# Three TensorE visits of a recurrence pair joined to their neighbours in a hybrid attention and RWKV-7 layer

## The edit

The low-rank products for decay and rate (ZA) are done in the visit of the scores (S), which is now SZ. The head sum for the bonus (BO) follows the transposes of the probabilities (PTR) in one visit, PB. Probabilities times values (PV) precede the intra-chunk products (LM) in one visit, PL; their result goes to PSUM bank 3 in place of bank 7. VectorE computes the bonus values (bv) ahead of the attention residue (atl). The warm-up ahead of LM is dropped, and LM no longer waits for ath. A pair has 21 visits in place of 24, and 53.3 shares in place of 56.8.

```diff
-VISITS = (("S", 1.0), ("ZA", 1.5), ("KG", 8.0), ("PTR", 3.0), ("PV", 2.0), ("BO", 3.0), ("LM", 4.0), ("XT", 3.5),
+VISITS = (("SZ", 2.0), ("KG", 8.0), ("PB", 4.0), ("PL", 5.0), ("XT", 3.5),
...
-        s += ["at", "rt", "pc", "btE", "btO", "ktE", "ktO", "atl", "bv"]
+        s += ["at", "rt", "pc", "btE", "btO", "ktE", "ktO", "bv", "atl"]
...
-    s = ["s", "vt", "z", "a", "kn", "g", "ptr", "pv", "bo"]
+    s = ["s", "vt", "z", "a", "kn", "g", "ptr", "bo", "pv"]
...
-                yield pr.t("ZA")
                 pe.wait_ge(lor, 2 * (b + 1))
                 low_rank("z", 6, slice(0, 64), 0, 12)
                 low_rank("a", 7, slice(64, 128), 0, 12)
...
-                yield pr.t("PTR")
+                yield pr.t("PB")
                 pe.wait_ge(V, pr.at("V", "pn"))
                 for c in pr.chs:
                     for j in range(4):
...
-                yield pr.t("PV")
-                pe.wait_ge(A, pr.at("A", f"ptr{pr.chs[-1]}"))
-                for c in pr.chs:
-                    for kv in range(2):
-                        r = half_rows(kv)
-                        out = PS[r, 7, 256 * c:256 * c + 256].rearrange("p (a w) -> p a w", a=4)
-                        mm = pe.matmul(out, vtk[:, c, r], ptk[:, c, :, r], start=True, stop=True)
-                step("pv")
-                mm.then_inc(Tn, 1)
-
-                yield pr.t("BO")
                 pe.wait_ge(G, pr.at("G", "bo2"))
                 pe.wait_ge(V, pr.at("V", "n1"))
                 step("bo")
                 pe.matmul(PS[:, 5, 0:4 * W], mat[:, M_HEAD], flat(cc), start=True, stop=True).then_inc(Tn, 1)
 
-                yield pr.t("LM")
-                warm()
+                yield pr.t("PL")
+                pe.wait_ge(A, pr.at("A", f"ptr{pr.chs[-1]}"))
+                for c in pr.chs:
+                    for kv in range(2):
+                        r = half_rows(kv)
+                        out = PS[r, 3, 256 * c:256 * c + 256].rearrange("p (a w) -> p a w", a=4)
+                        mm = pe.matmul(out, vtk[:, c, r], ptk[:, c, :, r], start=True, stop=True)
+                step("pv")
+                mm.then_inc(Tn, 1)
+
                 pe.wait_ge(V, pr.at("V", "bv"))
-                pe.wait_ge(A, pr.at("A", "ath"))
...
                 yield pr.t("XT")
+                pe.wait_ge(V, pr.at("V", "ydO0"))
                 warm()
...
-                yield pr.t("PV", 0.8)
-                dve.wait_ge(A, pr.at("A", "ath"))
-                tt_("atl", atl[:, :, pr.c0:pr.c0 + W].rearrange("p a (c w) -> p a c w", c=n),
-                    PS[:, 7, 0:256 * n].rearrange("p (c a w) -> p a c w", c=n, a=4),
-                    ath[:, :, pr.c0:pr.c0 + W].rearrange("p a (c w) -> p a c w", c=n), ALU.subtract)
-                yield pr.t("BO", 0.4)
+                yield pr.t("PB", 0.5)
                 dve.wait_ge(Tn, pr.at("T", "bo"))
                 own("ktO")
                 tt_("bv", v4(kt), q4(5, W), xs(8), ALU.mult)
+                yield pr.t("PL", 0.35)
+                dve.wait_ge(A, pr.at("A", "ath"))
+                tt_("atl", atl[:, :, pr.c0:pr.c0 + W].rearrange("p a (c w) -> p a c w", c=n),
+                    PS[:, 3, 0:256 * n].rearrange("p (c a w) -> p a c w", c=n, a=4),
+                    ath[:, :, pr.c0:pr.c0 + W].rearrange("p a (c w) -> p a c w", c=n), ALU.subtract)
```

More of the change, by code:

```diff
@@ L708, in xsl @@
                     return rw[r, plane, pr.c0 + a:pr.c0 + (W if z is None else z)]
-                yield pr.t("S")
+                yield pr.t("SZ")
                 if prev:
@@ L755, in pair_steps @@
                 mm.then_inc(Tn, 1)
-                yield pr.t("PV")
+                pe.wait_ge(G, pr.at("G", "bo2"))
+                pe.wait_ge(V, pr.at("V", "n1"))
+                step("bo")
+                pe.matmul(PS[:, 5, 0:4 * W], mat[:, M_HEAD], flat(cc), start=True, stop=True).then_inc(Tn, 1)
+                yield pr.t("PL")
                 pe.wait_ge(A, pr.at("A", f"ptr{pr.chs[-1]}"))
@@ L1109, in go @@
                     act.activation(out, in_, func, **kw).then_inc(A, 1)
-                yield pr.t("S", 0.3)
+                yield pr.t("SZ", 0.3)
                 act.wait_ge(G, pr.at("G", "kk"))
                 go("ksq", v4(pp), v4(kk), ACT.Square)
-                yield pr.t("S", 0.5)
+                yield pr.t("SZ", 0.4)
                 act.wait_ge(Tn, pr.at("T", "vt"))
                 go("vt", vtk[:].rearrange("p c w -> p (c w)")[:, 0:128 * n], PS[:, 5, 0:128 * n], ACT.Copy)
-                yield pr.t("ZA", 0.3)
+                yield pr.t("SZ", 0.5)
                 if pr.before:
@@ L1145, in pair_steps @@
                 go("ip", v4(ip), v4(cc), ACT.Exp, scale=0.5 * EXPM05)
-                yield pr.t("PTR", 0.3)
+                yield pr.t("PB", 0.3)
                 act.wait_ge(Tn, pr.at("T", "ptr"))
@@ L1149, in pair_steps @@
                     go(f"ptr{c}", ptk[:, c].rearrange("p a w -> p (a w)"), PS[:, 3 + c, :], ACT.Copy)
-                yield pr.t("PV", 0.4)
+                yield pr.t("PL", 0.2)
                 act.wait_ge(Tn, pr.at("T", "pv"))
                 go("ath", ath[:, :, pr.c0:pr.c0 + W].rearrange("p a (c w) -> p a c w", c=n),
-                   PS[:, 7, 0:256 * n].rearrange("p (c a w) -> p a c w", c=n, a=4), ACT.Copy)
+                   PS[:, 3, 0:256 * n].rearrange("p (c a w) -> p a c w", c=n, a=4), ACT.Copy)
                 def flat2(t):
@@ L1276, in xs @@
                     return rw[:, first:first + 4, pr.c0:pr.c0 + W]
-                yield pr.t("S", 0.1)
+                yield pr.t("SZ", 0.1)
                 pool.wait_ge(Tn, pr.at("T", "s"))
@@ L1294, in pair_steps @@
                 tt_("bo2", v4(cc), v4(cc), v4(kt), ALU.mult)
-                yield pr.t("LM", 0.5)
+                yield pr.t("PL", 0.6)
                 for c in pr.chs:
@@ L1533, in c4 @@
                     return t.rearrange("p (c a) -> p c a", a=4)
-                yield pr.t("S", 0.4)
+                yield pr.t("SZ", 0.4)
                 dve.wait_ge(Tn, pr.at("T", "s"))
@@ L1614, in pair_steps @@
                 tt_("bv", v4(kt), q4(5, W), xs(8), ALU.mult)
+                yield pr.t("PL", 0.35)
[3 more added lines that the diff above has]
+                    ath[:, :, pr.c0:pr.c0 + W].rearrange("p a (c w) -> p a c w", c=n), ALU.subtract)
                 def q8(bank_, r=slice(0, 128), c0=0, width_=CH):
                     return PS[r, bank_, c0:c0 + 4 * width_].rearrange("p (a w) -> p a w", a=4)
-                yield pr.t("LM", 0.3)
+                yield pr.t("PL", 0.5)
                 for c in pr.chs:
```

## What the kernel has to compute

```python
s = jnp.einsum('bnqhgd,bnkhd->bnhgqk', qb, kband) * ATT_SCALE
p = sink_softmax(s, sinks.reshape(N_KV_HEADS, GQA_GROUP))
o = jnp.einsum('bnhgqk,bnkhd->bnqhgd', p.astype(v.dtype), vband)
...
w_log = -jax.nn.softplus(-(w0 + jnp.tanh(dw) @ w2)) - 0.5
decay = jnp.exp(-jnp.exp(w_log))
a = jax.nn.sigmoid(a0 + da @ a2)
g = jax.nn.sigmoid(dg) @ g2
...
bonus = jnp.sum(rh * kh * r_k, axis=-1, keepdims=True) * vh
out = (on + bonus.reshape(B, T, RWKV_WIDTH)) * g
```

## The kernel as it stood

| what | value |
|---|---|
| time, median of 3 runs | 3572.9 us |
| the profiled execution's own time | 3572.61 us |
| its span | 3570.7 us |
| TensorE matmuls busy | 3422.4 us, 96% |
| VectorE, ScalarE, GpSimd busy | 51%, 37%, 14% |
| mean granted TensorE clock | 0.989 |
| TensorE idle until the bonus values were there (DVE kt, ahead of L783) | 13.4 us in 7 waits |
| until the transposed probabilities were there (ACT ptk, ahead of L763) | 9.3 us in 4, longest 4.0 |
| until the values' transpose was copied (ACT vtk, ahead of L744) | 6.9 us in 5 |
| until the probabilities were there (DVE sm, ahead of L753) | 3.8 us in 6 |
| start to start of two neighbouring dense matmuls | 0.23 us |
| a warm-up of four matmuls in the first block (L705) | 0.61 us |

### Profiler output for the unedited kernel

The page is one execution under the profiler, slowest core; times in us unless marked ns, Lnnn a source line. Parts: engine busy times, 40 slices in busy tenths (PEclk is TensorE's granted clock), DMA queues, the critical chain, the costliest instruction groups (busy, mean ns, idle before and its releaser), DMA issues. The chain is left out here.

```text
span 3570.7 us, 66129 instructions
## 1 busy us (share of the span) xinstructions
PE 3422.4 (96%) x28123; PEld 2863.3 (80%) x28123; DVE 1815.9 (51%) x2863; ACT 1318.9 (37%) x2334; POOL 505.5 (14%) x413
## 2 busy tenths in 40 slices
PE   6999989998999999998999999999999999989998
PEld 4777778876777778886777787998777778989998
DVE  3454454437555455346456447335655554563344
ACT  3333333434434344344334334324433332332222
POOL 1021120003111012013012003002211211110000
PEclk9999999999999999999999999999999999999999
DMA  3211143221212244322122236232111123432222
GB/s 107 89 49 43 43 136 95 92 96 63 71 61 62 87 159 142 95 96 78 59 66 66 77 95 202 89 110 97 55 49 54 55 70 112 146 96 89 89 89 79
DMA packets 120819, 313.08 MB, mean 88 GB/s; under 512 B 17232, under 2 KB 21968, under 8 KB 120528
## 3 DMA queue, kind: packets, MB, share of 16 engines
q1 hardware_dynamic: 120528, 308.85, 27.1%
HBM read 282.80 MB, written 26.10 MB: 87 GB/s over the span
## 5 line engine op out<-in xcount | busy, mean ns | idle before, releaser
L660 PE MATMUL PS<-hh,wh 128*128 128x512 f32 (+1 forms) x3200 | 1071.4, 367 | 29.7 <-DVE xres L1405 7.8
L660 PE MATMUL PS<-hl,wh 128*128 128x512 f32 (+1 forms) x3200 | 1026.5, 353 | 0.0
L660 PE MATMUL PS<-hh,wl 128*128 128x512 f32 (+1 forms) x3200 | 1024.9, 353 | 0.0
L960 ACT ACTIVATE wh<-raw 128x512 fp32r<-128x512 f32 x944 | 593.0, 630 | 1165.6 <-PE PS L660 1125.9
L1325 DVE TENSOR_TENSOR wl<-raw,wh 128x512 fp32r<-128x512 f32 x944 | 687.0, 730 | 585.2 <-ACT wh L960 571.9
L660 PEld LDWEIGHTS PS<-hh,wh 128*128 128x128 f32 x3200 | 564.2, 189 | 144.2 <-issue 42.2
L660 PEld LDWEIGHTS PS<-hh,wl 128*128 128x128 f32 x3200 | 563.8, 189 | 83.8
L660 PEld LDWEIGHTS PS<-hl,wh 128*128 128x128 f32 x3200 | 565.7, 189 | 79.7 <-issue 9.1
L660 PE MATMUL PS<-fh,wh 128*128 128x512 f32 (+1 forms) x880 | 295.8, 369 | 18.9 <-POOL fl L1238 15.3
L1238 POOL TENSOR_TENSOR fl<-acc,fh 128x512 fp32r<-128x512 f32 (+1 forms) x88 | 116.3, 1321 | 1213.0 <-ACT fh L1024 1213.0
L660 PE MATMUL PS<-fl,wh 128*128 128x512 f32 (+1 forms) x880 | 282.8, 354 | 0.0
(11 more groups left out here) (236 smaller groups left out, 4236.2 us busy)
## 6 DMA issues: line engine op xcount, KB each, us to landing
raw<-w SPq DMA_DIRECT2D x384, 512.0 KB, 3.5
raw<-w SPq DMA_DIRECT2D x160, 256.0 KB, 2.8
gate_scratch<-gst SPq DMA_DIRECT2D x48, 256.0 KB, 2.0
gb<-gate_scratch SPq DMA_DIRECT2D x24, 512.0 KB, 4.7
xin<-x SPq DMA_DIRECT2D x32, 256.0 KB, 5.3
xres<-x SPq DMA_DIRECT2D x24, 256.0 KB, 3.8
y<-xres SPq DMA_DIRECT2D x24, 256.0 KB, 4.3
gate_scratch<-gst SPq DMA_DIRECT2D x16, 272.0 KB, 2.0
```

The costliest lines, as they stand in the source:

```text
L660: mm = pe.matmul(PS[:, bank(t) + f, 0:t.cols], wt[:, cols], mov[:, m, f * t.cols:f * t.cols + t.cols], start=(first and a == 0), stop=(n = ...
L960: act.activation(wh[h % 4][:], src, ACT.Copy).then_inc(hi_done, 1)
```

## On the chip

New time over old: 1.0021, so close to no change.

With the change the kernel takes 3582.8 us (median of 12 executions) against 3574.2 us for the kernel before in the same comparisons: ratio 1.0021, 95% interval 1.0012 to 1.0030. It is slower by about 0.2%; 3586 us had been forecast, in the range 3571 to 3601.

What follows compares the result with a forecast made beforehand. TensorE, busy for 96% of the span with a strictly in-order queue, was taken to bound the kernel. Switches -9, warm-up -2, new wait +25, half-speed matmuls +6, bonus-value waits -7: +13 us, 3586 us, likely range 3571 to 3601.

Steps and rivals of the forecast that it cites:

- The new wait in the bonus visit: At the joined bonus visit TensorE waits for GpSimd's second bonus product: 15 + 6 + 4 = 25 us added.
- The waits for the bonus values: TensorE's waits for the bonus values, 13.4 us, should shrink by 7, since these are computed ahead of the attention residue.
- The saved switches: Three visits fewer for each of 17 pairs save 0.19 us a visit, 9.7 us, less where visits already touched: 9.
- Half-speed matmuls after the waits: In the last block, idle stretches as long as the new waits bring half-speed matmuls after them: 6 us added.
- The rival: GpSimd's product arrives sooner, or its wait only replaces later ones, leaving saved switches and bonus waits: near 3560 us; faster 0.15.

## Review

### Why the prediction was right

The main cause of the slower time is the wait that the bonus join (the head sum of the bonus right behind the transposes of the probabilities, in one visit) puts into TensorE's in-order queue. TensorE stands idle for 34.2 us ahead of the head sum of the bonus until GpSimd has the second bonus product, where it had waited 0.2 us before. Three measured steps lead to the result. The bonus join alone, with all other visits in their old places, took the kernel from 3575.2 to 3604.2 us (+29.0). Adding the rest of the change, still in the old places (the other two joins, VectorE's new order, the dropped warm-up), brought it to 3590.4 us (-13.8). The change itself, which also moves the joined visits forward, takes 3582.8 us (-7.6 more). The sum is +7.6 us, against 8.7 us measured for the change in its own comparisons. Which part gave back how much of the 13.8 us was not tried.

That the wait is what makes the join dear is shown at fixed places: with all three joins in the old places and another operand for the head sum, so that TensorE's wait there goes from 42.0 to 2.5 us and the work stays (the bonus is then left out of the result), the kernel took 3565.2 us in place of 3590.4. The wait is not the whole of it, though. At the places of the change as made the same edit brought no gain, 3589.4 us in place of 3582.8: the intra-chunk products had been moved forward as well, and TensorE then waited 32.4 us for VectorE's bonus values. The wait can be saved only where that visit stands late enough.

Point by point:

- The new wait in the bonus visit. Forecast from the gap between the end of the transposes and the end of GpSimd's product: 3 us for each of 5 pairs in the last block, 0.7 us for 8 in the middle ones, and 5 us for each of 4 in the first, less 4 us for each of the old waits there for the copied probabilities; 25 us net. Measured: 9.6 us in the last block, 6.0 in the middle ones, 18.6 in the first, and net of the old waits there (9.3 and 0.2 us) 24.7 us. That the sum was met is luck: the last block gave 9.6 in place of 15, and the first 9.1 in place of 4, because the old waits had been put at 16 us where the table of before has 9.3 in all. The gap read from the rows was right for the old places: with the bonus join alone the five pairs of the last block waited 14.5 us, and the pair that had been read as 3.8 waited 3.93. In the change that pair waited 1.66 us; its norm visit had a larger share, and TensorE had already waited 1.49 us in it for the copied transpose of the values, 0.33 before. How much each of the two took back was not tried.
- The waits for the bonus values. Forecast: 7 us less of 13.4, because VectorE computes them ahead of the attention residue. Measured: 12.0 less, 1.4 left, but not for that reason. With the bonus join alone and VectorE's old order they were down to 0.6 us, and with the wait for the bonus product taken out of the change they were 32.4 us. They vanished because TensorE came later. It was one chain of work, and it was paid at an earlier visit.
- The saved switches. Forecast: 9 us, from 0.19 us for entering and leaving a visit, times 51. This is the term that was mis-sized: by the starts in the two traces it comes to about 1 us for 17 pairs, because the cost of one visit was taken for all three joins. The score join (low-rank products right behind the transposes of the score visit) saves 0.02 us for each pair: the low-rank products start 0.37 us after the transposes, where before a dense matmul started 0.20 us after them and the way out and back cost 0.19. Alone on the kernel before it changed the time by a ratio of 1.0002 (0.9993 to 1.0011). The join of probabilities times values with the intra-chunk products saves 0.21 us in a middle pair: the intra-chunk products start 1.02 us after those, much as a dense matmul had (1.01), and the steps of 0.33 and 0.35 us on the way out and back, in place of 0.23 each, are gone. The bonus join costs 0.15 us there besides its wait: the head sum had cost nothing to enter (0.23 us after a dense matmul), and the wait begins at the listed end of the transposes, 1.03 us after their start, where a dense matmul had started after 0.80 and taken 0.08 more than others.
- Half-speed matmuls after the waits. Forecast: 6 us in the last block, behind the new waits. Measured: the last stretch has 6.3 us more busy time at a granted clock of 0.98 in place of 0.99. By the timeline, dense matmuls in it that are listed with over 0.57 us rose from 27 to 53; most of these stand 0.43 us from the next start in place of 0.23, so the 26 more cost some 5 us. The size was met, but by luck, for only 7 of the 26 more follow the new waits. 19 stand in the norm visit (the one after the scores), behind the low-rank products for the gate, where the kernel before has none, and these products took 2.0 us longer in all. The waits just ahead of them are those of before to 0.01 us (1.33, 1.33 and 1.54). In the fourth pair the other wait in that visit, 0.36 us, is the same too; the products before, and after:

```profile
2764.74 1.16 PE L733 MATMUL PS<-rw,lora 128*128 128x128 f32 x8 [1.33 <-ACT zz__97 L1109]
```

```profile
2769.42 1.89 PE L733 MATMUL PS<-rw,lora 128*128 128x128 f32 x8 [1.33 <-ACT zz__97 L1105]
```

  With the score visit apart again there are 21 of them, and with all joins in the old places and no wait for the bonus product still 9. What put the clock down there stays open. Of the head sums themselves, two show the levels, one in the first block after 4.31 us of waiting, one in the last block after 2.81; the granted clock over both is 0.50 (1.2 GHz), and at 1.00 (2.4 GHz) the same two matmuls took 1.02 us in the middle pair of the kernel before:

```profile
251.46 2.08 PE L759 MATMUL PS<-cc__100,mat 128*128 128x512 f32 x2 [4.31 <-POOL cc__100 L1269]
...
2588.76 2.07 PE L759 MATMUL PS<-cc__100,mat 128*128 128x512 f32 x2 [2.81 <-POOL cc__100 L1269]
```

  The Trainium skill, "TensorE: Matmul & The Clock Gate", section "HAM oscillation — how this bites in real kernels", says that a TensorE that is kept waiting long enough between groups of matmuls falls back to the lower clock and starts the next group in it. The trace agrees for these two waits, with 2.08 and 2.07 us; after the waits of 1.06 and 1.66 us the head sum took 1.12 and 1.13 us.
- A term that was not in the sum: the waits of the dense products for the split feed-forward activations fell from 15.3 to 0.7 us, and those for the second norm's split input rose from 6.7 to 11.4. With the bonus join alone the first were still 13.0 us, and with all joins in the old places 4.4, so they go with the places and the order of a pair's pieces; which piece moved which wait was not tried.

So the forecast of 3586 us was near (3582.8), and the cause that it named, the wait for GpSimd's product, was the right one; that the number came so close is luck. About 8 us of switches were not saved, against about 10 us of waits in the dense products that went away and 5 us more than forecast off the waits for the bonus values. The rival, that the new wait would only replace later ones, was half true: the later waits did go, but they had been 22.9 us together where the new ones are 35.9.

### What to carry to other kernels

When two pieces of work share one visit of an in-order engine, the visit waits for the later of their inputs, so join pieces whose inputs are ready together; a saved switch is worth tenths of a microsecond and a wait whole ones. Before taking a wait out, look for the next one on the same chain: it may be hidden behind the first, and the gain comes only when the later visit has room as well. Price a join by the starts of the pieces as they would stand next to each other, not by the cost of leaving and entering alone.

### What the runs showed of the hardware that was not expected

A change of shape between two groups of small matmuls can cost as much as the way to the dense products and back: 0.37 us from the start of two transposes to the first 64-row product, against 0.20 us to a dense matmul and 0.19 us for the way out and back.

Waits of the same length can also put the clock down at different points, so that the first group after a wait doesn't tell whether it fell. After 3.09 us of waiting at the bonus visit, both in the second middle block, the head sum took 2.07 us with the bonus join alone, at a granted clock of 0.50. In the run with all joins in the old places it took 1.12 us at 1.00, and the clock fell 1.4 us after its start, at the third dense matmul behind it (0.62 us):

```profile
1689.01 2.07 PE L760 MATMUL PS<-cc__100,mat 128*128 128x512 f32 x2 [3.09 <-POOL cc__100 L1272]
```

```profile
1679.71 1.12 PE L759 MATMUL PS<-cc__100,mat 128*128 128x512 f32 x2 [3.09 <-POOL cc__100 L1269]
...
1681.14 0.62 PE L660 MATMUL PS<-hh,wl 128*128 128x512 f32 x1
```
